# Down projection: five of eleven weight slots as seven block products in place of eight

## The edit

In slots 2, 4, 6, 8 and 9 of the down projection the 2 by 2 block product (two token tiles, two chunks, two column halves) is formed by Strassen's scheme in Winograd's form: seven block products of sums of blocks, 21 matmuls. Four products have a sum of weight blocks as an operand, four a sum of activation blocks. The weight sums (four of 128 x 512 per slot) are formed by GpSimd from the raw slot, and then split like weights: ACT copies them in two pieces of 1024, DVE subtracts all 2048; of the slot itself the last 1536 columns are split, in a separate piece. The activation sums are formed and split by DVE and ACT during the gate and up stage. Three products go straight into the four old banks; the other four are summed over the five slots in banks 4 to 7, and are added to the residual in `xs` by ACT, DVE and GpSimd after slot 9, in which the order of the products is another. The buffers of the sums lie in memory that earlier stages used.

```diff
+SEVEN = (2, 4, 6, 8, 9)
+SEVEN_SLOT = [FIRST["dn"] + _r for _r in SEVEN]
...
+        s_sum = scr[:, 1536:2048]
+        w_sum = scr[:, 4096:6144]
...
+        s_hl = [z.rearrange("p (x n) -> p x n", x=2) for z in
+                (vw_flat[:, 0:1024], vw_flat[:, 1024:2048], cmpr[:, 0:1024],
+                 s_tail[:, 0:1024], s_tail[:, 1024:2048])]
+        w_sum_hl = [h_hl[:, :, :, :].rearrange("p k x s -> p (k x s)").rearrange("p (x n) -> p x n", x=2),
+                    w_sum_odd[:, :].rearrange("p (x n) -> p x n", x=2)]
+        both_tiles = pbuf[:, 1024:1536]
+        mixed = pbuf[:, 1536:2048]
+        third = pcT[:, :, :].rearrange("p v s -> p (v s)")
...
+            for q, i in enumerate(SEVEN_SLOT):
+                r = i % RAW
+                pool.wait_ge(landed[r], 16 * (i // RAW + 1))
+                if q > 0:
+                    pool.wait_ge(lo_ready, SEVEN_SLOT[q - 1] + 1)
+                if q == 1:
+                    pool.wait_ge(a_lo_ready, FF)
+                if q == 0:
+                    pool.wait_ge(a_lo_ready, FF - 1)
+                    pool.wait_ge(gu_scaled, FF)
+                pool.tensor_tensor(w_sum[:, 0:512], raw[:, r, 512:1024], raw[:, r, 0:512], ALU.add).then_inc(w_summed, 1)
+                pool.tensor_tensor(w_sum[:, 512:1024], raw[:, r, 1024:1536], raw[:, r, 0:512], ALU.add).then_inc(w_summed, 1)
+                pool.wait_ge(w_summed, 4 * q + 1)
+                pool.tensor_tensor(w_sum[:, 1024:1536], w_sum[:, 0:512], raw[:, r, 1024:1536], ALU.add).then_inc(w_summed, 1)
+                pool.wait_ge(w_summed, 4 * q + 3)
+                pool.tensor_tensor(w_sum[:, 1536:2048], w_sum[:, 1024:1536], raw[:, r, 1536:2048], ALU.add).then_inc(w_summed, 1)
+            pool.wait_ge(third_copied, 1)
+            pool.tensor_tensor(part(1, 1), part(1, 1), third, ALU.subtract).then_inc(third_added, 1)
+            pool.tensor_tensor(part(1, 0), part(1, 0), third, ALU.add).then_inc(third_added, 1)
...
+                if i in SEVEN_SLOT:
+                    q = SEVEN_SLOT.index(i)
+                    sc.activation(w_hi[:, i % HL, 512:2048], raw[:, i % RAW, 512:2048], ACT.Copy).then_inc(plain_hi, 1)
+                    sc.wait_ge(w_summed, 4 * q + 2)
+                    sc.activation(w_sum_hl[q % 2][:, 0, 0:1024], w_sum[:, 0:1024], ACT.Copy)
+                    sc.wait_ge(w_summed, 4 * q + 4)
+                    sc.activation(w_sum_hl[q % 2][:, 0, 1024:2048], w_sum[:, 1024:2048], ACT.Copy).then_inc(hi_ready, 1)
+                    return
...
+                    if j % 2 == 0 and j // 2 - 1 in SEVEN:
+                        q = SEVEN.index(j // 2 - 1)
+                        sc.wait_ge(s_summed, 3 * q + 3)
+                        sc.activation(s_hl[q][:, 0, :], s_sum, ACT.Copy).then_inc(s_hi_ready, 1)
...
+            sc.wait_ge(product_done, 1)
+            sc.activation(both_tiles, psum[4], ACT.Copy).then_inc(first_copied, 1)
+            sc.wait_ge(product_done, 2)
+            sc.activation(third, psum[7], ACT.Copy).then_inc(third_copied, 1)
...
+                    q, s, r = SEVEN_SLOT.index(i), i % HL, i % RAW
+                    ve.wait_ge(plain_hi, q + 1)
+                    ve.tensor_tensor(w_lo[:, s, 512:2048], raw[:, r, 512:2048], f(w_hi[:, s, 512:2048]),
+                                     ALU.subtract).then_inc(plain_lo, 1)
+                    ve.wait_ge(hi_ready, i + 1)
+                    ve.tensor_tensor(w_sum_hl[q % 2][:, 1, :], w_sum, f(w_sum_hl[q % 2][:, 0, :]), ALU.subtract).then_inc(lo_ready, 1)
...
+                if j >= 3 and j % 2 == 1 and (j - 3) // 2 in SEVEN:
+                    q = SEVEN.index((j - 3) // 2)
+                    ve.wait_ge(s_hi_ready, q + 1)
+                    ve.tensor_tensor(s_hl[q][:, 1, :], s_sum, f(s_hl[q][:, 0, :]), ALU.subtract).then_inc(s_lo_ready, 1)
...
+                if 2 <= j <= FF and j % 2 == 0 and j // 2 - 1 in SEVEN:
+                    q = SEVEN.index(j // 2 - 1)
+                    quarter = sa.rearrange("p b n -> p (b n)").rearrange("p (c n) -> p c n", n=P)
+                    ve.wait_ge(a_prod, j)
+                    ve.tensor_tensor(s_sum[:, 0:2 * P].rearrange("p (c n) -> p c n", c=2), quarter[:, 1:2, :].broadcast_to([P, 2, P]),
+                                     quarter[:, 0:4:3, :], ALU.subtract).then_inc(s_summed, 1)
+                    ve.wait_ge(s_summed, 3 * q + 1)
+                    ve.tensor_tensor(s_sum[:, 2 * P:3 * P], s_sum[:, P:2 * P], quarter[:, 0, :], ALU.subtract).then_inc(s_summed, 1)
+                    ve.wait_ge(s_summed, 3 * q + 2)
+                    ve.tensor_tensor(s_sum[:, 3 * P:4 * P], s_sum[:, 2 * P:3 * P], quarter[:, 2, :], ALU.add).then_inc(s_summed, 1)
...
+            ve.wait_ge(first_copied, 1)
+            ve.tensor_tensor(part(0, 1), psum[4], part(0, 1), ALU.add).then_inc(product_read, 1)
+            ve.wait_ge(product_done, 3)
+            ve.tensor_tensor(both_tiles, psum[6], both_tiles, ALU.add).then_inc(product_read, 1)
+            ve.wait_ge(product_read, 2)
+            ve.wait_ge(product_done, 4)
+            ve.tensor_tensor(mixed, psum[5], both_tiles, ALU.subtract).then_inc(product_read, 1)
+            ve.wait_ge(product_read, 3)
+            ve.tensor_tensor(part(0, 0), mixed, part(0, 0), ALU.add).then_inc(product_read, 1)
+            ve.wait_ge(third_added, 1)
+            ve.tensor_tensor(part(1, 1), both_tiles, part(1, 1), ALU.add).then_inc(product_read, 1)
+            ve.wait_ge(third_added, 2)
+            ve.tensor_tensor(part(1, 0), mixed, part(1, 0), ALU.add).then_inc(product_read, 1)
+            ve.wait_ge(product_read, 6)
...
+            def seven(i, r):
+                q, s = SEVEN_SLOT.index(i), i % HL
+                last = q == len(SEVEN) - 1
+                pe.wait_ge(a_lo_ready, 2 * r + 2)
+                pe.wait_ge(s_lo_ready, q + 1)
+                def a_of(c, t):
+                    return a_hi[:, 2 * r + c, t * P:(t + 1) * P], a_lo[:, 2 * r + c, t * P:(t + 1) * P]
+                def s_of(n):
+                    return s_hl[q][:, 0, n * P:(n + 1) * P], s_hl[q][:, 1, n * P:(n + 1) * P]
+                def w_of(n):
+                    return w_hi[:, s, n * 512:(n + 1) * 512], w_lo[:, s, n * 512:(n + 1) * 512]
+                def p_of(n):
+                    return w_sum_hl[q % 2][:, 0, n * 512:(n + 1) * 512], w_sum_hl[q % 2][:, 1, n * 512:(n + 1) * 512]
+                def product(bank, left, right):
+                    return three(bank, *left, *right, q == 0, last)
+                def into(t, n, left, right):
+                    return three(acc(USE["dn"] + 2 * t + n)[:, :], *left, *right, False, (r, t, n) == (FF // 2 - 2, 1, 1))
+                pe.wait_ge(plain_lo, q + 1)
+                ins = product(psum[4], a_of(0, 0), w_of(1))
+                if last:
+                    ins.then_inc(product_done, 1)
+                else:
+                    into(0, 1, a_of(1, 0), w_of(3))
+                    into(0, 0, s_of(3), w_of(2))
+                slot_ready(i)
+                for bank, left, right in ((7, 0, 1), (6, 2, 2), (5, 1, 0)):
+                    ins = product(psum[bank], s_of(left), p_of(right))
+                    if last:
+                        ins.then_inc(product_done, 1)
+                if last:
+                    into(0, 1, a_of(1, 0), w_of(3))
+                    into(0, 0, s_of(3), w_of(2))
+                into(1, 1, a_of(1, 1), p_of(3)).then_inc(slot_done, 1)
...
+                if i in SEVEN_SLOT:
+                    seven(i, r)
+                    continue
                 if 0 <= r < FF // 2:
...
                             if (r, t, n) == (FF // 2 - 1, 1, 1):
+                                pe.wait_ge(product_read, 2)
```

More of the change, by code:

```diff
@@ L103, in hybrid_layer @@
         xs = sb("xs", [P, T2, D])
+        with nc.sbuf_tensor("w_sum_odd", [P, 4096], F32R) as w_sum_odd:
+            pass
         scr = sb("scr", [P, 6144])
@@ L109, in hybrid_layer @@
         act = sb("act", [P, 12416], F32R)
+        with nc.sbuf_tensor("s_tail", [P, 2048], F32R) as s_tail:
+            pass
         v_sb = sb("v_sb", [P, T2, 512])
@@ L189, in f, with part @@
             return ap.bitcast(F32)
+        vw_flat = vw[:, :, :, :, :].rearrange("p x g j d -> p (x g j d)")
+        s_hl = [z.rearrange("p (x n) -> p x n", x=2) for z in
[6 more added lines that the diff above has]
+        third = pcT[:, :, :].rearrange("p v s -> p (v s)")
+        def part(t, n):
+            return xs[:, t, n * 512:(n + 1) * 512]
         def acc(u):
@@ L251, in hybrid_layer @@
         dn_done, res_ready, stored = sem("dn_done"), sem("res_ready"), sem("stored")
+        s_summed, s_hi_ready, s_lo_ready = sem("s_summed"), sem("s_hi_ready"), sem("s_lo_ready")
+        w_summed, plain_hi, plain_lo = sem("w_summed"), sem("plain_hi"), sem("plain_lo")
+        product_done, product_read = sem("product_done"), sem("product_read")
```

(1 more changed line is left out.)

## The program it belongs to

```python
D_MODEL = 1024; SEQ = 256
D_FF = -(-8 * D_MODEL // (3 * 256)) * 256      # 2816
...
    x = x + (mg[:, :, 0] * y_a + mg[:, :, 1] * y_b) @ w_o[l]
    h2 = rmsnorm(x, norm2[l])
    x = x + (jax.nn.silu(h2 @ w_gate[l]) * (h2 @ w_up[l])) @ w_down[l]
```

## The kernel as it stood

| | before |
|---|---|
| median of 3 runs | 479.34 us (479.28 to 480.67) |
| profiled execution, its own time | 480.22 us |
| its span in the trace | 478.5 us |
| PE busy | 472.4 us (99%), 2768 matmuls |
| PE weight loads busy | 408.8 us (85%) |
| DVE busy | 355.7 us (74%) |
| ACT busy | 283.8 us (59%) |
| Pool (GpSimd) busy | 16.7 us (3%) |
| chain that ended last, by engine | PE 78%, DVE 14%, DMA 4%, ACT 2% |
| granted TensorE clock | 9 or more tenths in every slice, mean 1.00 |

### Its profile

The page is one execution under the profiler, slowest core; times in us unless marked ns, Lnnn a source line. Parts: engine busy times, 40 slices in busy tenths (PEclk is TensorE's granted clock), DMA queues, the critical chain, the costliest instruction groups (busy, mean ns, idle before and its releaser), DMA issues.

```text
span 478.5 us, 7298 instructions
## 1 busy us (share of the span) xinstructions
PE 472.4 (99%) x2768; PEld 408.8 (85%) x2768; DVE 355.7 (74%) x633; ACT 283.8 (59%) x460; POOL 16.7 (3%) x28
## 2 busy tenths in 40 slices
PE   7999999999999999999999999999999999999997
PEld 7998997788999878888888888888888888888886
DVE  4999899698898886765845757877777777764332
ACT  5755976777778896656653535755555555443320
POOL 2000210220000000000000000000000000000000
PEclk9999999999999999999999999999999999999999
DMA  8744979724242445343343351655544555554402
GB/s 317 268 166 189 377 294 261 272 90 175 89 166 99 158 163 209 108 158 127 138 168 121 152 208 59 262 211 203 202 175 177 177 188 201 208 195 177 175 1 88
DMA packets 12993, 85.78 MB, mean 179 GB/s; under 512 B 1568, under 2 KB 1824, under 8 KB 3104
## 3 DMA queue, kind: packets, MB, share of 16 engines
q1 hardware_dynamic: 12240, 82.65, 47.5%
q0 software_dynamic: 432, 2.10, 1.5%
q10 hardware_dynamic: 288, 0.58, 0.4%
HBM read 83.22 MB, written 1.05 MB: 176 GB/s over the span
## 4 chain that ended last, share of the span: by engine, by line
PE 78%; DVE 14%; DMA 4%; ACT 2%; issue 1%; DVEq 0%; ACTq 0%
PE bank L1177 16%; PE bank L1144 14%; PE bank L1146 14%; PE bank L1145 14%; PE bank L1180 8%; DVE w_lo L708 5%; DMA raw<-stream_dram 3%; PE bank L1362 2%; DVE scr L1005 2%; PE bank L1260 2%; PE bank L1394 2%; PE bank L1371 1%; DMA xs<-x_dram 1%; PE bank L1446 1%; ACT w_hi L385 1%
## 5 line engine op out<-in xcount | busy, mean ns | idle before, releaser
L708 DVE TENSOR_TENSOR w_lo<-raw,w_hi 128x2048 fp32r<-128x2048 f32 x72 | 164.7, 2289 | 50.5 <-ACT w_hi L385 50.1
L385 ACT ACTIVATE w_hi<-raw 128x2048 fp32r<-128x2048 f32 x72 | 137.9, 1916 | 46.4 <-PE bank L1146 38.9
L1177 PE MATMUL bank<-h_hl,w_hi 128*128 128x512 f32 x336 | 80.4, 391 | 0.0
L1177 PEld LDWEIGHTS bank<-h_hl,w_hi 128*128 128x128 f32 x336 | 61.7, 188 | 12.0
L1144 PE MATMUL bank<-w_hi,h_hl 128*128 128x512 f32 x160 | 63.6, 398 | 0.0
L1146 PE MATMUL bank<-w_hi,h_hl 128*128 128x512 f32 x160 | 62.4, 390 | 0.0
L1145 PE MATMUL bank<-w_lo,h_hl 128*128 128x512 f32 x160 | 62.4, 390 | 0.0
L1144 PE MATMUL bank<-w_hi,act 128*128 128x512 f32 x150 | 59.0, 394 | 0.1
L1146 PE MATMUL bank<-w_hi,act 128*128 128x512 f32 x150 | 58.5, 390 | 0.0
L1145 PE MATMUL bank<-w_lo,act 128*128 128x512 f32 x150 | 58.4, 389 | 0.0
L1180 PEld LDWEIGHTS bank<-h_hl,w_lo 128*128 128x128 f32 x336 | 43.1, 191 | 1.7
(11 more groups left out here) (256 smaller groups left out, 736.4 us busy)
## 6 DMA issues: line engine op xcount, KB each, us to landing
raw<-stream_dram SPq DMA_DIRECT2D x72, 1024.0 KB, 4.8
w<-stream_dram SPq DMA_DIRECT2D x4, 1024.0 KB, 9.5
raw<-stream_dram SPq DMA_DIRECT2D x2, 512.0 KB, 7.0
act<-act POOLq DMA_DIRECT2D x2, 512.0 KB, 13.1
xs<-x_dram POOLq DMA_DIRECT2D x1, 1024.0 KB, 5.4
out_dram<-xs SPq DMA_DIRECT2D x3, 256.0 KB, 2.0
xs<-x_dram ACTq DMA_DIRECT2D x1, 512.0 KB, 4.6
xs<-x_dram SPq DMA_DIRECT2D x1, 512.0 KB, 4.8
```

Source lines behind the costliest of these rows:

```text
L385: sc.activation(w_hi[:, i % HL, :], raw[:, i % RAW, :], ACT.Copy).then_inc(hi_ready, 1)
L708: ve.tensor_tensor(w_lo[:, i % HL, :], raw[:, i % RAW, :], f(w_hi[:, i % HL, :]), ALU.subtract).then_inc(lo_ready, 1)
L1177: ins = pe.matmul(acc(u + mt)[:, :], w_hi[:, s, c:c + P], a_hl[:, k, :, :].rearrange("p x s -> p (x s)"), start=n == 0, stop=n == 2 * KC - ...
```

## Measured

Run time went up by 3.1%.

The kernel became slower: 494.7 us as the median of 5 runs (493.58 to 495.26) against 479.28 us for the kernel before, ratio 1.0313, 95% interval 1.0295 to 1.0332. The profiled execution's span went from 478.5 to 493.5 us.

What follows compares the result with a forecast made beforehand. The prediction took TensorE to bound the down projection: 479.3 us less 3.4 for fifteen products saved, plus 8 of waiting for weight sums, gives 484 us, range 475.5 to 489.

Steps and rivals of the forecast that it cites:

- The direction and the mechanism: Down projection: weight parts arrive too late for TensorE; 484 us against 479.3, chance of slower 0.59.
- Pool and DVE take turns: Seven-product slots: Pool's reads and DVE's two-input subtractions exclude each other, making a pair of slots 10.9 us or more.
- The saving: Down projection: three 512-column products fewer in each of five slots, 15 × 0.227 = 3.4 us.
- the extra folding of four banks: End of the down projection: some six adds of about 0.7 us, hidden behind the last slot's 5.4 us.
- the size of the waits: TensorE in the down projection: about 1 us each in slots 4, 6 and 8, 5 us in slot 9.
- The prediction's sum for a pair of slots: Seven-product plus ordinary slot: sums 4.6, subtractions 1.7, 2.3 and 2.3, together 10.9 us or more against TensorE's 10.2.
- a one-input cast of twice the width: Pool row of 1024 elements, 1.04 us, from which a sum was put at 1.05 to 1.25 us.
- 8.6 us of work: Slot 9, directly after slot 8: 8.6 us of sums and subtractions in TensorE's 4.8, with 5 us of waiting expected.

## Looking back

### Why the prediction was half right

**The direction and the mechanism were right.** The forecast was a loss, 484 us (475.5 to 489), because the weight sums would come too late for TensorE, Pool's reads and DVE's two-input subtractions taking turns. Measured were 494.7 us, above that range. The main cause of the outcome is the chain that makes the weight sums: four sums on GpSimd, a copy on ACT, a subtraction on DVE. With the sums alone left out the kernel took 476.8 us, against 480.0 for the kernel before; with them 494.7. The trace of the changed kernel has TensorE waiting 13.4 us, in each of the five slots, and each time for the subtraction of the sums.

**That Pool and DVE take turns is shown.** In the changed kernel a 128 x 512 sum took 1.28 us alone and 2.6 to 3.2 us when DVE subtracted two SBUF tensors at the time. With DVE's subtraction of the slot's own last 1536 columns left out, which is no link of the chain, the second sum went from a mean of 2.20 to 1.29 us, the cycle of two slots from 12.15 to 10.64 us, and the kernel from 494.7 to 487.3 us. The Trainium skill ("SBUF — State Buffer", sections "Who interferes with whom" and "Summary: rules for kernel authors") says that a VectorE instruction with two SBUF inputs contends with a GpSimd instruction that reads SBUF, and that the second one to issue blocks fully; this trace agrees, as a sum issued 0.23 us after a subtraction ended 1.15 us after the subtraction did, nearly its whole undisturbed 1.28 us.

**The saving was right.** Fifteen matmuls of 0.227 us were put at 3.4 us, and the extra folding of four banks at nothing; without the weight sums the kernel gained 3.1 us.

**The step that failed is the size of the waits.** The prediction's sum for a pair of slots was 4.6 us of sums, 1.7 and 2.3 us of subtractions for the seven-product slot and 2.3 us for the ordinary one, 10.9 us against TensorE's 10.2, from which it took about 1 us of waiting in three slots, none in slot 2 and 5 us in slot 9, 8 us in all. Measured was a cycle of 12.15 us and waits of 1.7, 2.1, 1.7, 1.6 and 6.3 us. Two terms were off. ACT's copy of the second half of the sums, 1.06 us between the last sum and the subtraction, was left out. And four undisturbed sums take 5.2 us, not 4.6, since a sum takes 1.28 us; the estimate had been drawn from a one-input cast of twice the width, 1.04 us. With both, the prediction's way of adding gives 12.6 us; the trace has 12.15, mostly because the two subtractions lengthened the first two sums by 3.4 us (to 5.97) and not by their full 4.0. In slot 2, where no wait was forecast, the sums began only at 420.48 us, when DVE had finished an activation chunk, and the second took 2.81 us beside the plain subtraction (that of the slot's own columns); with the plain subtractions left out the wait there was 0.16 us.

**Slot 9 is a loss of its own.** It follows slot 8 directly. The prediction set 8.6 us of work against 4.8 us of TensorE's, a difference of 3.8, and took 5 us of waiting without saying what the rest is. In the trace TensorE had less than a slot to work on: from the arrival of slot 8's sums (467.61 us) it ran 15 matmuls until 471.31, 3.7 us, since slot 9 starts one product that needs no weight sum where the other slots start three. The chain took 10.0 us (to 477.64), its first sum stretched to 2.67 us by slot 9's own plain subtraction: 10.0 - 3.7 = 6.3 us of waiting. With the plain subtractions left out its four sums ran undisturbed, the chain took 8.7 us, and TensorE still waited 5.0 us there. With slot 9 as an ordinary slot the kernel took 487.9 us.

**A term was missing: the clock.** The forecast priced a wait by its length only. After the 6.3 us wait thirteen matmuls ran in steps of 0.43 us in place of 0.23, at a granted clock of 0.50, the lower level of 1.2 GHz, which costs about 2.7 us. With that the sum is 13.4 us of waits, about 1.4 us beside them (around each of the five waits the matmuls took some 0.28 us more than the wait and their usual steps), 2.7 us of clock, less 3.4 us: 14.1 of the 15.0 us between the two profiled spans. Of the rest 0.3 us is a pause in slot 0, 0.4 us lies behind the last matmul (4.63 us to the end of the span in place of 4.25), and some 0.2 us is not placed. Of the 10.7 us by which the forecast fell short, then, 5.4 are waits (13.4 in place of 8), 2.7 the clock and 1.4 what stands beside the waits.

**What stays open.** A second buffer for the sums brought 490.3 us: the waits of two slots vanished and the sums were stretched to 9 us by the subtractions they then met. So the single buffer has a share of about 4 us, and the shares of the buffer, of the turns and of slot 9 overlap: they were each measured alone and do not add up. That slot 9's order of products costs some of its wait is read from the trace; no run kept the order of the other slots there. No kernel was run in which the sums come neither late nor in DVE's way.

### What to carry to other kernels

Moving work to an idle engine is free only if its instructions don't take turns with those of a busy one, as Pool's sums and DVE's two-input subtractions did here: where they may, add the two engines' work over the same stretch, and compare the sum with the bound (here 5.2 + 1.75 + 2.3 + 2.3 = 11.5 us for two slots that TensorE finishes in 10.2). Write the chain of a new operand link by link, the copies between the engines included, and compare its length with the time until the slot that uses it; here two neighbouring slots that both needed such an operand left it 3.7 us in place of 10.2. A wait on TensorE can cost more than its length, because the matmuls behind it may run at the lower clock (here 2.7 us after a wait of 6.3).

### What was not expected of the hardware

The granted clock fell after waits that differ: after 6.3 us in the changed kernel, after 5.0 us in slot 9 with the plain subtractions left out, after 2.14 and 3.0 us with slot 9 as an ordinary slot, but not after 2.09 us in slot 4 of the changed kernel; with two buffers of sums it fell after 3.27 us in slot 4 and not after 3.32 us in slot 9. At the lower level a 512-column matmul stepped 0.427 us, at the higher 0.227. What decides between them is not settled by these runs.

When both engines had work queued, Pool and DVE alternated instruction by instruction: in the changed kernel a subtraction, a sum, the next subtraction, the next sum ended at 445.47, 446.6, 448.23 and 449.38 us. Neither engine ran two in a row.
